# Gate and up products on the two row halves of the array, in two banks added afterwards

### What does this kernel compute?

```python
h2 = rms_norm_2(x, g_ffn[layer])
x = x + (jax.nn.silu(h2 @ w_ffn_gate[layer]) * (h2 @ w_ffn_up[layer])) @ w_ffn_down[layer]
```

### What was edited?

In steps 1 to 10 each product over 128 rows becomes two over 64 rows, one on rows 0 to 63 into bank b, one on rows 64 to 127 into bank 4 + b. ScalarE copies bank 4 + b to SBUF, and VectorE adds bank b to the copy. For a gate tile silu follows on the sum; for an up tile the product with the silu result is taken from SBUF. TensorE waits for these sums before it enters the same banks in the step after. Step 0 stays as it was, and step 1 is written out of the loop because it waits for step 0's readers.

```diff
@@ ScalarE, one step
                             sc.wait_ge(tile_done, f * 4 + (t0 + j + 1))
-                            if not first:
+                            if first:
+                                act_fn(L[:, j, :], bank[j][:, :], ACT.Silu).then_inc(gsilu, 1)
+                            else:
                                 sc.wait_ge(act_done, f * 2)
-                            act_fn(L[:, j, :], bank[j][:, :], ACT.Silu).then_inc(gsilu, 1)
+                                act_fn(L[:, j, :], bank[4 + j][:, :], ACT.Copy).then_inc(half_out, 1)
+                        for j in range(0 if first else 2):
+                            sc.wait_ge(gate_sum, f * 2 + (j - 1))
+                            act_fn(L[:, j, :], L[:, j, :], ACT.Silu).then_inc(gsilu, 1)
 
                         sc.wait_ge(raw_in[n0 % 2], f * 16 + (ffn_u[0].arrived + 16))
                         sc.wait_ge(tile_done, f * 4 + (t0 + 2))
                         act_fn(w_hi[:, n0 % 2, :], raw[:, n0 % 2, :], ACT.Copy).then_inc(hi_done, 1)
+                        for j in range(0 if first else 2):
+                            sc.wait_ge(tile_done, f * 4 + (t0 + j + 3))
+                            act_fn(L[:, 2 + j, :], bank[6 + j][:, :], ACT.Copy).then_inc(half_out, 1)
@@ VectorE
+                    def gate_sums(f):
                         for j in range(2):
-                            gated(f, j, pool[:, bass.ds(f * (2 * T) + T * j, T)])
-                    gated(FFN_STEPS - 1, 0, act[:, NFF - 2, :])
+                            ve.wait_ge(half_out, f * 4 + (j - 3))
+                            v.tensor_tensor(L[:, j, :], bank[j][:, :], L[:, j, :], ALU.add).then_inc(gate_sum, 1)
+
+                    def gated_sums(f, j, x):
+                        ve.wait_ge(half_out, f * 4 + (j - 1))
+                        v.tensor_tensor(L[:, 2 + j, :], bank[2 + j][:, :], L[:, 2 + j, :], ALU.add).then_inc(up_sum, 1)
+                        ve.wait_ge(up_sum, f * 2 + (j - 1))
+                        ve.wait_ge(gsilu, f * 2 + (j + 1))
+                        v.tensor_tensor(x, L[:, 2 + j, :], L[:, j, :], ALU.mult).then_inc(act_done, 1)
...
+                    gated_sums(FFN_STEPS - 1, 0, act[:, NFF - 2, :])
                     split_act_lo(down_u[0])
-                    gated(FFN_STEPS - 1, 1, act[:, NFF - 1, :])
+                    gated_sums(FFN_STEPS - 1, 1, act[:, NFF - 1, :])
@@ TensorE, one step
-                                    pe.wait_ge((gsilu, act_done)[j], f * 2 + (m - 1))
+                                    if not second:
+                                        pe.wait_ge((gate_sum, up_sum)[j], f * 2 + (m - 3))
+                                    else:
+                                        pe.wait_ge((gsilu, act_done)[j], m + 1)
...
-                                    ins = mm(bank[2 * j + m][:, :], w[:, k, P * m:P * m + P], x[:, k, :],
-                                             start=n == 0, stop=n == len(products) - 1)
+                                    ends = dict(start=n == 0, stop=n == len(products) - 1)
+                                    if first:
+                                        ins = mm(bank[2 * j + m][:, :], w[:, k, P * m:P * m + P], x[:, k, :], **ends)
+                                    else:
+                                        for half in range(2):
+                                            rows = slice(DH * half, DH * half + DH)
+                                            ins = mm(bank[4 * half + 2 * j + m][:, :], w[rows, k, P * m:P * m + P],
+                                                     x[rows, k, :], **ends)
...
                     ffn_step(0, first=True)
-                    with pe.Fori(1, FFN_STEPS) as f:
+                    ffn_step(1, second=True)
+                    with pe.Fori(2, FFN_STEPS) as f:
                         ffn_step(f)
```

More of the change, by code:

```diff
@@ L684, in build @@
     ffn_last, turned_last[0] = turned_last[0], None
-    ffn_at = dict(tile=count["tile_done"], n=ffn_u[0].n, waits=[left[b] for b in range(4)])
+    ffn_at = dict(tile=count["tile_done"], n=ffn_u[0].n, waits=[left[b] for b in range(8)])
     assert ffn_u[0].n == out2_u[-1].n + 1
@@ L689, in build @@
     fresh[0] = None
-    left[0], left[1] = [("gsilu", NFF - 1)], [("gsilu", NFF)]
-    left[2], left[3] = [("act_done", NFF - 1)], [("act_done", NFF)]
+    left[0], left[1] = [("gate_sum", NFF - 3)], [("gate_sum", NFF - 2)]
+    left[2], left[3] = [("up_sum", NFF - 3)], [("up_sum", NFF - 2)]
     for j, u in enumerate(ffn_u):
@@ L895, in build @@
         ffn_half = sem("ffn_half")
+        half_out, gate_sum, up_sum = sem("half_out"), sem("gate_sum"), sem("up_sum")
         last_half, last_res = sem("last_half"), sem("last_res")
@@ L906, in build @@
                        h_hi_done=h_hi_done, col_done=col_done,
-                       rows_done=rows_done, mix_done=mix_done, gsilu=gsilu, act_done=act_done, part_done=part_done,
+                       rows_done=rows_done, mix_done=mix_done, gsilu=gsilu, gate_sum=gate_sum, up_sum=up_sum, act_done=act_done, part_done=part_done,
                        tile_done=tile_done, diff_evac=diff_evac, pt_done=pt_done, pt_dve=pt_dve, lg_done=lg_done, o_out=o_out, ix_relu=ix_relu, kc_done=kc_done,
@@ L1818, in gated @@
                         v.tensor_tensor(x, bank[2 + j][:, :], L[:, j, :], ALU.mult).then_inc(act_done, 1)
-                    with ve.Fori(0, FFN_STEPS - 1) as f:
+                    def gate_sums(f):
                         for j in range(2):
-                            gated(f, j, pool[:, bass.ds(f * (2 * T) + T * j, T)])
-                    gated(FFN_STEPS - 1, 0, act[:, NFF - 2, :])
+                            ve.wait_ge(half_out, f * 4 + (j - 3))
[6 more added lines that the diff above has]
+                        v.tensor_tensor(x, L[:, 2 + j, :], L[:, j, :], ALU.mult).then_inc(act_done, 1)
+                    for j in range(2):
+                        gated(0, j, act[:, j, :])
+                    with ve.Fori(1, FFN_STEPS - 1) as f:
+                        gate_sums(f)
+                        for j in range(2):
+                            gated_sums(f, j, pool[:, bass.ds(f * (2 * T) + T * j, T)])
+                    gate_sums(FFN_STEPS - 1)
+                    gated_sums(FFN_STEPS - 1, 0, act[:, NFF - 2, :])
                     split_act_lo(down_u[0])
-                    gated(FFN_STEPS - 1, 1, act[:, NFF - 1, :])
+                    gated_sums(FFN_STEPS - 1, 1, act[:, NFF - 1, :])
         @block.tensor
@@ L2172, in _, with ffn_step @@
                     t0, n0 = e["tile"], e["n"]
-                    def ffn_step(f, first=False):
+                    def ffn_step(f, first=False, second=False):
                         for j in range(2):
@@ L2181, in ffn_step @@
                                     wait_free(pe, e["waits"][2 * j + m])
-                                else:
-                                    pe.wait_ge((gsilu, act_done)[j], f * 2 + (m - 1))
+                                    if j == 1 and m == 1:
+                                        for b in range(4, 8):
+                                            wait_free(pe, e["waits"][b])
+                                else:
+                                    if not second:
+                                        pe.wait_ge((gate_sum, up_sum)[j], f * 2 + (m - 3))
+                                    else:
+                                        pe.wait_ge((gsilu, act_done)[j], m + 1)
                                 fresh_tile = first and j == 0 and m == 0
```

### Where does the old version spend its time?

The page is one execution under the profiler, slowest core; times in us unless marked ns, Lnnn a source line. Parts: engine busy times, 40 slices in busy tenths (PEclk is TensorE's granted clock), DMA queues, the critical chain, the costliest instruction groups (busy, mean ns, idle before and its releaser), DMA issues.

```text
span 1059.3 us, 14455 instructions
## 1 busy us (share of the span) xinstructions
PE 1049.7 (99%) x5545; PEld 844.1 (80%) x5545; DVE 509.0 (48%) x1061; ACT 448.8 (42%) x788; POOL 400.2 (38%) x300
## 2 busy tenths in 40 slices
PE   9999999999999999999999999999999999999997
PEld 8877897767678876888777888888888888888886
DVE  6766788875752316998587344230000000032444
ACT  6444457676653425233465414342221221233533
POOL 3455520001025333446000255434435354465772
PEclk9999999999999999999999999999999999999999
DMA  9541141201032331332221232223232323323221
GB/s 298 184 120 51 34 119 41 75 17 44 28 120 80 72 117 43 101 99 80 80 80 41 80 104 95 91 77 110 80 118 79 114 84 104 114 80 100 82 97 80
DMA packets 84724, 95.72 MB, mean 90 GB/s; under 512 B 8121, under 2 KB 70930, under 8 KB 84666
## 3 DMA queue, kind: packets, MB, share of 16 engines
q1 hardware_dynamic: 83706, 92.46, 28.0%
q0 software_dynamic: 560, 2.12, 0.6%
q10 hardware_dynamic: 400, 0.35, 0.1%
HBM read 92.80 MB, written 2.12 MB: 90 GB/s over the span
## 4 chain that ended last, share of the span: by engine, by line
PE 94%; DVE 4%; ACT 1%; issue 1%; POOL 0%; DVEq 0%; ACTq 0%; POOLq 0%
PE bank L1882 56%; PE bank L2194 23%; PE bank L1940 4%; PE bank L1971 3%; PE bank L2012 3%; PE bank L1988 1%; DVE L L1478 1%; PE bank L2169 1%; PE bank L1833 1%; PE bank L2098 1%; PE bank L2045 1%; DVE L L1524 1%; DVE pool L1483 0%; PE bank L2001 0%; PE bank L1964 0%
## 5 line engine op out<-in xcount | busy, mean ns | idle before, releaser
L1042 POOL TENSOR_TENSOR w_lo<-raw,w_hi 128x512 fp32r<-128x512 f32 (+1 forms) x190 | 267.2, 1436 | 415.7 <-ACT w_hi L1104 403.0
L1882 PE MATMUL bank<-h_hi,w_hi 128*128 128x512 f32 (+1 forms) x560 | 224.0, 400 | 0.3 <-ACT h_hi L1315 0.2
L1882 PE MATMUL bank<-h_hi,w_lo 128*128 128x512 f32 (+1 forms) x560 | 218.6, 390 | 0.0
L1882 PE MATMUL bank<-h_lo,w_hi 128*128 128x512 f32 (+1 forms) x560 | 217.8, 390 | 0.0
L1082 POOL TENSOR_TENSOR w_lo<-raw,w_hi 128x512 fp32r<-128x512 f32 x88 | 110.7, 1290 | 133.5 <-ACT w_hi L1353 67.1
L1104 ACT ACTIVATE w_hi<-raw 128x512 fp32r<-128x512 f32 (+3 forms) x94 | 111.2, 1213 | 116.1 <-PE bank L1882 113.8
L1882 PE MATMUL bank<-w_hi,h_hi 128*128 128x512 f32 (+2 forms) x397 | 145.3, 366 | 0.0
L1882 PE MATMUL bank<-w_lo,h_hi 128*128 128x512 f32 (+2 forms) x397 | 144.5, 364 | 0.0
L1882 PE MATMUL bank<-w_hi,h_lo 128*128 128x512 f32 (+2 forms) x397 | 144.5, 364 | 0.0
L2194 PE MATMUL bank<-h_hi,w_hi 128*128 128x512 f32 x352 | 137.1, 389 | 0.0
L2194 PE MATMUL bank<-h_hi,w_lo 128*128 128x512 f32 x352 | 137.0, 389 | 0.0
(11 more groups left out here) (213 smaller groups left out, 1260.3 us busy)
## 6 DMA issues: line engine op xcount, KB each, us to landing
raw<-in_w_in SPq DMA_DIRECT2D x29, 1024.0 KB, 5.3
raw<-in_w_ffn_gate SPq DMA_DIRECT2D x11, 1024.0 KB, 5.4
raw<-in_w_ffn_up SPq DMA_DIRECT2D x11, 1024.0 KB, 5.4
raw<-in_w_out SPq DMA_DIRECT2D x8, 1024.0 KB, 5.0
raw<-in_w_ffn_down SPq DMA_DIRECT2D x8, 1024.0 KB, 5.1
raw<-in_w_in SPq DMA_DIRECT2D x8, 512.0 KB, 4.6
pool<-in_cmp_w SPq DMA_DIRECT2D x4, 1024.0 KB, 9.1
raw<-in_w_ffn_down SPq DMA_DIRECT2D x4, 768.0 KB, 4.3
```

The source lines that it names most:

```text
L1042: nc.gpsimd.tensor_tensor(w_lo[:, u.n % 2, cols], raw[:, u.n % 2, cols], w_hi[:, u.n % 2, cols].bitcast(F32), ALU.subtract).then_inc(lo_do ...
L1882: ins = mm(bank[t.bank][0:t.m, 0:u.width if u.token else T], stationary, moving, start=first and n == 0, stop=last and n == len(products) ...
```

### How long did it take before?

| | before |
|---|---|
| time, median of 3 runs (lowest to highest) | 1061.14 us (1061.12 to 1061.37) |
| span of the profiled execution | 1059.3 us |
| TensorE products, busy | 1049.7 us, 99% |
| TensorE weight loads, busy | 844.1 us, 80% |
| VectorE, busy | 509.0 us, 48% |
| ScalarE, busy | 448.8 us, 42% |
| GpSimd, busy | 400.2 us, 38% |
| gate and up products (line 2194) | 1056, first start 693.2 us, last 933.0 us |
| their share of the chain that ended last | 23% |
| granted TensorE clock in that stage | 1.00 |

### What happened to the run time?

Change in run time: +0.3%.

The changed kernel takes 1063.66 us (median of 8 runs, 1063.54 to 1065.38) against 1061.14 us: the ratio is 1.003, 95% interval 1.002 to 1.004. It is slower by 2.5 us. The prediction was 1050.5 us, in a range of 1047 to 1057: a gain of about 11 us was forecast, and a small loss came.

The account below looks back on a forecast made before the run. TensorE was taken to set the gate and up stage's time; 13 us saved on 960 pairs, less about 2 us of idle TensorE at its end, net about 11 us, gave 1050.5 us, range 1047 to 1057.

Parts of the forecast that it names:

- TensorE bounds the stage: Gate and up stage: products follow without a gap every 0.227 us, about 0.0135 us of each overhead at the change of weights.
- The halves run at once: Gate and up pairs: both row halves stream side by side, as four score products taking 1.07 us, not at least 1.71, show.
- Half-row products lose nothing between them: Gate and up stage, from the second step: 960 pairs at 0.213 instead of 0.227 us save 13 us.
- About 0.21 us go to entering and leaving the half-row form: Score product groups: 0.21 us left beside streaming belongs to changing form, not to each pair; gate and up never leaves it.
- The added copies and sums run beside TensorE: Gate and up stage: added work lies beside TensorE; gate weights' low part still ready about 1 us before its use.
- The end of the stage costs about 2 us: Start of down projection: activation splits behind ScalarE's last copy (0.62, 0.62, 0.69 us) leave TensorE idle about 2 us.
- If slower, then by pairs that cost more: Gate and up pairs at 0.266 us: 38 us more and 2 at the end, about 1101 us; chance of slower 0.11.

### Why was the prediction wrong?

The main cause: a product in fp32r, the type of the split parts, carries a fixed 13 ns beside its columns at both heights, 128 and 64 rows, and running on half the rows takes nothing off it. With one row half alone the products started every 0.227 us, as the full products did and as the pairs did (a pair is one product on each row half); so two halves at once do the same work in the same time. What remained of the change was its price, a 2.03 us wait of TensorE at the start of the down projection and about 0.4 us for entering and leaving the half-row form, 2.5 us together.

Point by point:

- *TensorE bounds the stage, at one product in 0.227 us, of which 0.0135 is not streaming.* Right: with 256 columns the pairs were 0.120 us apart, so 0.0133 us stays when the streaming halves. That it is spent "at the change of weights" is not shown (see what stays open).
- *The halves run at once.* Right. Both products of a pair start within 4 ns, and the pair takes no longer than one half alone.
- *Half-row products lose nothing between them, since the score products on row halves cost the same in four as in eight instructions; so a pair takes 0.213 us.* This is the step that failed: a pair took 0.2268 us. The score products differ from the gate and up products in two things, height and type, and the whole difference was put down to height. The score products are plain f32. With the gate and up pairs turned to plain f32, each instruction streaming as long as an fp32r product, the pairs started every 0.216 us; in fp32r they start every 0.227. (For the plain f32 score products themselves the reading was right.) The term was to be 960 x 0.0135 = 13 us and is nil.

  The trace before the change could have told it. The attention stage has both types at full height:

```profile
165.50 0.28 PE L1882 MATMUL bank<-w_lo,h_hi 128*128 128x256 f32 x1
165.62 0.28 PE L1882 MATMUL bank<-w_hi,h_hi 128*128 128x256 f32 x1
...
167.86 1.16 PE L1988 MATMUL bank<-pool,PT 128*128 128x128 f32 x8
168.85 0.60 PE L1971 MATMUL bank<-const,L 128*128 128x128 f32 x4
```

  The fp32r products (L1882, 256 columns, one pass) are 0.12 us apart. The plain ones (L1988, 128 columns in two passes, so the same 0.1067 us of streaming) take 0.99 us for eight; in the single records 0.213 us pass behind the first, where the form changes, and 0.112 behind each of the others. So at full height, too, plain f32 has a gap of 5 ns and fp32r one of 13.

- *About 0.21 us go to entering and leaving the half-row form, and not to each pair.* Right that it is paid once, but the sum put it at nothing, and it came to about 0.4 us: the first two starts behind each change of form were some 0.1 us late. The 0.21 us had been read from the start of a group of score products to the start of the next group, and this stretch holds only two of the four late starts.
- *The added copies and sums run beside TensorE.* Right. Inside the stage TensorE waits for nothing, and the gate weights' low part was ready at 779.42 us, 1.3 us before TensorE entered the step that uses it (780.75), where 1 us was estimated.
- *The end of the stage costs about 2 us, since the last copy stands ahead of the first activation split on ScalarE.* Right: TensorE was idle for 2.03 us. (The copy's 0.62 us stands in no row of the kernel before; it took 0.60.) With the split put ahead of that copy the kernel took 1061.53 us against 1060.80 for the kernel before, and the wait was gone.
- *If slower, then by pairs that cost more, about 1101 us.* It was slower without that: the pairs cost what the full products did (0.2268 us against 0.227), and of the sum only the small term at the end was left, with the changes of form beside it.

The Trainium skill, page "TensorE: Matmul & The Clock Gate", section "Wait — 56ns, not 53.3ns?", gives about 2.5 ns beside N columns at 2.4 GHz for products one behind the other. The plain f32 pairs here agree (0.2159 us for 0.2133 of streaming); the fp32r products do not, with 13 ns.

The same page of the Trainium skill, section "The mechanism", lists that a weight load overlaps a running product only on other rows, though its text above the list also allows it for the background weight buffer. The run with one half alone does not agree with the list: a load on rows 0 to 63 starts at 800.32 us, as a product on the same rows does, and the next product follows 0.22 us after that one, no later than in the full-height kernel. So the load, 0.18 us long, was hidden already, and a second half had none left to hide.

What stays open: what inside the engine takes the 13 ns of an fp32r product. It does not shrink with the weight load: the kernel before has fp32r products with 72 weight columns (379 to 385 us), whose loads take 0.14 us instead of 0.19, and they start 0.231 us apart in the median, no closer than the others. Products without a new load were not tried, so whether the 13 ns lie in the change of weights is not shown.

### What carries over to other kernels?

Before a gap measured on one group of instructions is used for another, look for a group that differs in one thing only: here type and height differed at once, and a full-height group of each type stood in the same trace. Splitting a full-height product into two halves side by side moved the same columns in the same time here; the form can be expected to pay where the products are only half as high from the start, as the score products are, since two of them share one slot. When a stage's last result gets one more stop on an engine, look at what queues behind that stop in the same engine's order: the next stage's first operand was waiting there, and moving it ahead took the 2.03 us wait away.

### What did the runs show of the hardware?

- An fp32r product, with its weight load, costs 13 ns beside its columns at a granted clock of 1.00: it starts every 0.227 us at 512 columns (on 128 rows, on 64 rows alone, and as two halves at once) and every 0.120 us at 256. A plain f32 instruction costs 2 to 5 ns (0.2159 us for two passes of 256 columns on row halves, 0.112 us for two passes of 128 at full height).
- Entering the half-row form and leaving it cost TensorE about 0.2 us each. The Trainium skill, page "TensorEngine Tiling (Array Packing)", section "Key Properties", says that a change of tiling mode drains the engine; the trace agrees in so far as time is lost there, with 0.32 us instead of 0.227 to the first pair and 0.33 to the second.
- VectorE's product of two operands in SBUF and GpSimd's subtraction slow each other. The groups of the changed kernel (busy us, mean ns, idle before), then two single products from its timeline:

```profile
L1083 POOL TENSOR_TENSOR w_lo<-raw,w_hi 128x512 fp32r<-128x512 f32 x80 | 105.1, 1347 | 114.6 <-ACT w_hi L1368 73.0 <-ACT w_hi L1354 41.5
...
L1839 DVE TENSOR_TENSOR pool<-L 128x512 f32 x18 | 17.1, 949 | 4.1 <-DVE L L1836 4.1
L1836 DVE TENSOR_TENSOR L<-bank,L 128x512 f32<-128x512 f32 x20 | 13.8, 692 | 77.3 <-ACT L L1371 77.3
```

```profile
760.75 0.69 DVE L1839 TENSOR_TENSOR pool<-L 128x512 f32 x1 [0.23 <-DVE L L1836]
777.07 1.20 DVE L1839 TENSOR_TENSOR pool<-L 128x512 f32 x1 [0.23 <-DVE L L1836]
```

  The product from SBUF (L1839) takes 949 ns in the mean: 0.69 us where GpSimd rests, as at 760.75 us, and 1.20 where it works, as at 777.07. The sum that reads a bank (L1836) stays at 692 ns, beside a working GpSimd too. GpSimd's mean rose from 1290 to 1347 ns, and the piece that began beside that 1.20 us product took 1.75 us. It cost no time here: TensorE never waited for either engine inside the stage.
